# Two of the three products of a split matmul in one 512-wide matmul, with the bank's halves added on VectorE

**Profiler page.** One profiled execution on the slowest core, in us unless ns is written; L12 is line 12 of the kernel. 1 busy time (PEld: TensorE's weight loads), 2 busy tenths in 40 slices (PEclk: granted clock), 3 DMA queues, 4 the chain that ended last, 5 costly groups with the idle time before them and its releaser, 6 DMA issues. The chain is left out here.

```text
span 3565.5 us, 51338 instructions
## 1 busy us (share of the span) xinstructions
PE 3384.5 (95%) x21920; PEld 3095.3 (87%) x21920; DVE 2021.1 (57%) x2168; ACT 1465.6 (41%) x1545; POOL 197.3 (6%) x237
## 2 busy tenths in 40 slices
PE   7888998887999999999999989999999999999999
PEld 6676898887999999999987878779998899989997
DVE  5676589985454545454555554555545544444444
ACT  4554443433343433333333344544444433333332
POOL 0000003741000000000000000100000000000000
PEclk9898999998999999999999999999999999999999
DMA  5323444554555555555545544434455455555555
GB/s 193 142 102 111 177 158 162 167 191 175 213 189 213 189 212 189 211 187 210 187 183 216 189 173 148 168 128 147 166 178 189 161 182 181 187 197 180 189 181 173
DMA packets 103410, 632.27 MB, mean 177 GB/s; under 512 B 9872, under 2 KB 26896, under 8 KB 30608
## 3 DMA queue, kind: packets, MB, share of 16 engines
q1 hardware_dynamic: 103184, 629.00, 49.8%
HBM read 610.08 MB, written 18.87 MB: 176 GB/s over the span
## 5 line engine op out<-in xcount | busy, mean ns | idle before, releaser
L1700 DVE TENSOR_TENSOR w_lo<-w_raw,w_hi 128x2048 fp32r<-128x2048 f32 (+1 forms) x552 | 1262.4, 2289 | 1134.9 <-ACT w_hi L1372 1134.4
L1372 ACT ACTIVATE w_hi<-w_raw 128x2048 fp32r<-128x2048 f32 (+1 forms) x552 | 1051.6, 1907 | 687.6 <-PE bank L1241 502.3
L1239 PE MATMUL bank<-h_hi,w_hi 128*128 128x256 f32 x4480 | 1283.5, 286 | 14.5 <-DVE w_lo L1700 14.4
L1240 PE MATMUL bank<-h_lo,w_hi 128*128 128x256 f32 x4480 | 1275.6, 285 | 0.0
L1241 PE MATMUL bank<-h_hi,w_lo 128*128 128x256 f32 x4480 | 1274.9, 285 | 0.0
L1239 PEld LDWEIGHTS bank<-h_hi,w_hi 128*128 128x128 f32 x4480 | 868.2, 194 | 16.9 <-issue 10.2
L1240 PEld LDWEIGHTS bank<-h_lo,w_hi 128*128 128x128 f32 x4480 | 867.9, 194 | 0.4
L1241 PEld LDWEIGHTS bank<-h_hi,w_lo 128*128 128x128 f32 x4480 | 867.5, 194 | 0.0
L1239 PE MATMUL bank<-w_hi,hid_e_hi 128*128 128x512 f32 x896 | 349.5, 390 | 7.5 <-DVE w_lo L1700 7.5
L1240 PE MATMUL bank<-w_lo,hid_e_hi 128*128 128x512 f32 x896 | 349.1, 390 | 0.0
L1241 PE MATMUL bank<-w_hi,hid_e_lo 128*128 128x512 f32 x896 | 349.0, 390 | 0.0
(11 more groups left out here) (258 smaller groups left out, 2763.4 us busy)
## 6 DMA issues: line engine op xcount, KB each, us to landing
w_raw<-in_u_cols SPq DMA_DIRECT2D x128, 1024.0 KB, 4.8
w_raw<-in_v_rows SPq DMA_DIRECT2D x128, 1024.0 KB, 4.8
w_raw<-in_w_gu SPq DMA_DIRECT2D x88, 1024.0 KB, 4.8
w_raw<-in_w_down SPq DMA_DIRECT2D x44, 1024.0 KB, 4.8
w_raw<-in_w_gate SPq DMA_DIRECT2D x40, 1024.0 KB, 4.8
w_raw<-in_w_dil SPq DMA_DIRECT2D x24, 1024.0 KB, 4.8
w_raw<-in_w_out SPq DMA_DIRECT2D x16, 1024.0 KB, 4.8
w_raw<-in_w_pq SPq DMA_DIRECT2D x16, 1024.0 KB, 4.9
```

The costliest lines, as they stand in the source:

```text
L1239: e.matmul(out, st[0], mv[0], start=first, stop=False)
L1240: e.matmul(out, st[0], mv[1], start=False, stop=False)
L1372: e.activation(M.w_hi[p.i % N_SPLIT][:, 0:p.n], M.w_raw[p.i % N_RAW][:, 0:p.n], ACT.Copy).then_inc(a.sem("hi"), 1)
L1700: e.tensor_tensor(M.w_lo[s][:, 0:p.n], M.w_raw[r][:, 0:p.n], M.w_hi[s][:, 0:p.n].bitcast(F32), ALU.subtract).then_inc(v.sem("lo"), 1)
```

**Timings so far.**

| | before |
|---|---|
| time, median of 3 | 3566.16 us (3565.51 to 3567.79) |
| the profiled execution | 3567.26 us, span 3565.5 us |
| TensorE busy | 3384.5 us (95%), 21920 matmuls |
| VectorE busy | 2021.1 us (57%) |
| ScalarE busy | 1465.6 us (41%) |
| weight tiles in `gemm_cols` with 16 tiles to an output | 4480, each 3 matmuls 256 wide |
| splitting a chunk | ScalarE 1907 ns, VectorE 2289 ns, 552 chunks |
| a 1 MB chunk, from issue to landing | 4.8 us |
| mean granted TensorE clock | 0.977 of full |

**Reference program.**

```python
# first block: experts, 16384 of them, gates mostly zero
act = gelu(h @ u_emb.T)                 # 256 x 16384
...
# second block
g = sigmoid(gate + b_gate)              # gate: 256 x 4096, columns of h @ w_in
x = x + (g[:, :, 0] * y_a + g[:, :, 1] * y_b) @ w_o
gt, up = split(rms_norm_2(x, g_ffn) @ w_gate_up, 2)   # 2048 -> 2 x 5632
return x + (silu(gt) * up) @ w_down
```

**Modification.**

`h_hi` and `h_lo` become the two halves of one buffer `h_both`. In the expert product (parts 2 to 7 of 8), in both branch gates and in gate/up, `w_hi` meets both in one matmul with 2 x 256 moving columns, which fills a whole bank: hi x hi in its first half, hi x lo in its second. The third product is accumulated on the second half. VectorE then adds the halves into SBUF with a reduction over them, and ScalarE's function reads that sum in SBUF where it read the bank. The sigmoid of the first gate is taken in 16 pieces with its bias.

```diff
-        self.h_hi = at("h_hi", hhl, [P, KT, S], F32R)
-        self.h_lo = at("h_lo", hhl + 16 * KB, [P, KT, S], F32R)
+        self.h_both = at("h_both", hhl, [P, 2, KT, S], F32R)
+        self.h_hi, self.h_lo = self.h_both[:, 0], self.h_both[:, 1]
...
             ps = self.M.bank[bank][:, 0:S]
+            if both is not None:
+                ps = self.M.bank[bank][:].rearrange("p (h s) -> p s h", h=2)
...
-            m = three(M.bank[p.bank][:, 0:S], (M.w_hi[s][:, cut], M.w_lo[s][:, cut]),
-                      (p.hi[:, kt, :], p.lo[:, kt, :]), kt == 0, kt == p.tiles - 1)
+            if p.both is None:
+                m = three(M.bank[p.bank][:, 0:S], (M.w_hi[s][:, cut], M.w_lo[s][:, cut]),
+                          (p.hi[:, kt, :], p.lo[:, kt, :]), kt == 0, kt == p.tiles - 1)
+            else:
+                e.matmul(M.bank[p.bank][:], M.w_hi[s][:, cut], p.both[:, :, kt, :], start=kt == 0, stop=False)
+                m = e.matmul(M.bank[p.bank][:, S:2 * S], M.w_lo[s][:, cut], p.hi[:, kt, :], start=False,
+                             stop=kt == p.tiles - 1)
...
+    def take_u(k):            # VectorE
+        p, summed, free = k.info
+        if summed:
+            v.own()
+            v.wait_ge(*k.done)
+            for event in free:
+                v.wait_ge(*event)
+            e.tensor_reduce(M.acts[p % 2][:, k.n, :], k.ps, AX.X, ALU.add).then_inc(v.sem("main_v"), 1)
...
     def take_gu(k):           # VectorE
...
+            e.tensor_reduce(M.silu[s][:], k.ps, AX.X, ALU.add).then_inc(v.sem("gate_sum"), 1)
             return
-        i, s = k.n // 2, k.n // 2 % 4
         silu, _, rounded, _ = k.info
-        v.own()
-        v.wait_ge(*k.done)
+        e.tensor_reduce(M.up[:], k.ps, AX.X, ALU.add).then_inc(v.sem("up_sum"), 1)
+        v.own()
         v.wait_ge(*silu)
-        e.tensor_tensor(M.silu[s][:], k.ps, M.silu[s][:], ALU.mult).then_inc(v.sem("main_v"), 1)
+        e.tensor_tensor(M.silu[s][:], M.up[:], M.silu[s][:], ALU.mult).then_inc(v.sem("main_v"), 1)
```

More of the change, by code:

```diff
@@ L48 @@
 N_RAW, N_SPLIT, N_HOT = 2, 3, 16
+FUSED_FROM = 2
 COLS = [("conv_w", 4 * LT), ("conv_b", LT), ("fwd_ba", LT), ("fwd_bx", LT), ("fwd_lam", LT),
@@ L188, in __init__ @@
         self.silu = [at(f"silu_tmp{i}", o + 48 * KB + KB * i, [P, S]) for i in range(4)]
+        self.up = at("up_tmp", o + 52 * KB, [P, S])
         self.bank = [ctx.enter_context(nc.psum_tensor(f"bank{i}", [P, BANK], F32)) for i in range(8)]
@@ L211 @@
 Rows = namedtuple("Rows", "name i c0 k_here tiles banks free hi lo ready width marks takes")
-Cols = namedtuple("Cols", "name i j tiles bank free hi lo ready mark takes")
+Cols = namedtuple("Cols", "name i j tiles bank free hi lo both ready mark takes")
 Take = namedtuple("Take", "name n b ps done info")
@@ L246 @@
 FinalY = namedtuple("FinalY", "b ty r rooted ty_r mean")
-Sigmoid = namedtuple("Sigmoid", "done")
+Sigmoid = namedtuple("Sigmoid", "after done")
 class Att:
@@ L289 @@
     "dve": ("lo main_v flip_lo mean xn roped lru_half lru_done biased necked pt_v out_rows soft_v ylru lru_mean "
-            "ylru_lo att_rows routed best pick_begun picked hot1 hot2_v gated gate_lo x_final kr qr z_sum z_lo hid_lo"),
+            "g1_sum gate_sum up_sum ylru_lo att_rows routed best pick_begun picked hot1 hot2_v gated gate_lo x_final kr qr z_sum z_lo hid_lo"),
     "pool": "rooted lru_input hot2_g",
@@ L376, in gemm_rows, with gemm_cols @@
                 yield
-    def gemm_cols(self, name, hi, lo, ready, tiles, n_out, consume):
+    def gemm_cols(self, name, hi, lo, ready, tiles, n_out, consume, both=None):
         per = WCH // (P * tiles)
@@ L387, in gemm_cols @@
                 self.used[i] = mark
-            self.add(Cols(name, i, n % per, tiles, bank, free, hi, lo, ready, mark, takes))
+            self.add(Cols(name, i, n % per, tiles, bank, free, hi, lo, both, ready, mark, takes))
             ps = self.M.bank[bank][:, 0:S]
+            if both is not None:
+                ps = self.M.bank[bank][:].rearrange("p (h s) -> p s h", h=2)
             released, info = consume(n, ps, mark)
@@ L864, in u_products @@
         def u_products(p, gating):
+            both_halves = p >= FUSED_FROM
             def take_u(n, *rest):
@@ L869, in take_u @@
                 acts_done[p % 2].append(done)
-                return [done], (p, acts_free[p % 2])
+                if not both_halves:
+                    return [done], (p, None, acts_free[p % 2])
+                summed = self.event("main_v")
+                return [summed], (p, summed, acts_free[p % 2])
             next(gating, None)
             acts_done[p % 2] = []
-            for n, _ in enumerate(self.gemm_cols("u", M.h_hi, M.h_lo, f_ready, KT, PT, take_u)):
+            for n, _ in enumerate(self.gemm_cols("u", M.h_hi, M.h_lo, f_ready, KT, PT, take_u,
+                                                 both=M.h_both if both_halves else None)):
                 side.step()
@@ L1095, in take_g0 @@
             assert n < H2 or len(turned) == 8
-            g0.append(self.event("main_a"))
+            g0.append(self.event("main_v"))
             return [g0[n]], turned
@@ L1103, in second_mixer @@
         side.add(dil_flips(), rate=2)
-        side.beside(self.gemm_cols("g0", M.h_hi, M.h_lo, h_ready, KT, KT, take_g0))
+        side.beside(self.gemm_cols("g0", M.h_hi, M.h_lo, h_ready, KT, KT, take_g0, both=M.h_both))
         sig = self.event("sigmoid")
-        self.add(Sigmoid(sig))
+        self.add(Sigmoid(g0, sig))
         side.beside(self.gemm_cols("ya", M.om_hi, M.om_lo, om_ready, H2, KT, take_ya))
@@ L1116, in take_g1 @@
         def take_g1(n, *rest):
+            summed = self.event("g1_sum")
             g1.append(self.event("main_a"))
-            return [g1[n]], att_gone + dil_read
+            return [summed], att_gone + dil_read
         def take_yb(n, *rest):
@@ L1124, in take_yb @@
             return [read], (g1[n], h_free, summed, rounded)
-        side.beside(self.gemm_cols("g1", M.h_hi, M.h_lo, h_ready, KT, KT, take_g1))
+        side.beside(self.gemm_cols("g1", M.h_hi, M.h_lo, h_ready, KT, KT, take_g1, both=M.h_both))
         side.finish()
@@ L1149, in take_gu @@
                 if n % 2 == 0:
-                    silu[i] = self.event("main_a")
-                    return [silu[i]], silu_free[s]
-                read, rounded, split = self.event("main_v"), self.event("hid_hi"), self.event("hid_lo")
+                    summed, silu[i] = self.event("gate_sum"), self.event("main_a")
+                    return [summed], (summed, silu_free[s])
+                summed, read = self.event("up_sum"), self.event("main_v")
+                rounded, split = self.event("hid_hi"), self.event("hid_lo")
                 silu_free[s] = [split]
                 hid_ready.setdefault(i // 4, []).append(split)
-                return [read], (silu[i], read, rounded, hid_free)
-            for _ in self.gemm_cols("gu", M.h_hi, M.h_lo, f_ready, KT, 2 * tiles, take_gu):
+                return [summed], (silu[i], read, rounded, hid_free)
+            for _ in self.gemm_cols("gu", M.h_hi, M.h_lo, f_ready, KT, 2 * tiles, take_gu, both=M.h_both):
                 pass
@@ L1427, in take_u @@
     def take_u(k):
-        p, free = k.info
+        p, summed, free = k.info
+        acts = M.acts[p % 2][:, k.n, :]
         a.own()
+        if summed:
+            a.wait_ge(*summed)
+            e.activation(acts, acts, ACT.Gelu_apprx_tanh).then_inc(a.sem("main_a"), 1)
+            return
         a.wait_ge(*k.done)
@@ L1432, in take_u @@
             a.wait_ge(*event)
-        e.activation(M.acts[p % 2][:, k.n, :], k.ps, ACT.Gelu_apprx_tanh).then_inc(a.sem("main_a"), 1)
+        e.activation(acts, k.ps, ACT.Gelu_apprx_tanh).then_inc(a.sem("main_a"), 1)
     def take_v_last(k):
@@ L1491, in take_dil, with sigmoid, take_g1 @@
         squares(k, 128, 4)
-    def take_g0(k):
-        a.own()
[L1495 to L1511, removed]
+    def sigmoid(p):
+        for n in range(KT):
+            a.own()
+            a.wait_ge(*p.after[n])
+            cut = M.g_cols[:, n, :]
+            e.activation(cut, cut, ACT.Sigmoid, bias=M.col("b_gate_2", n)
+                         ).then_inc(a.sem("sigmoid" if n == KT - 1 else None), 1)
+    def take_g1(k):
+        cut = M.g1_cols[:, k.n, :]
+        a.own()
+        a.wait_ge("g1_sum", k.n + 1)
+        e.activation(cut, cut, ACT.Sigmoid, bias=M.col("b_gate_2", KT + k.n)).then_inc(a.sem("main_a"), 1)
     def take_yb(k):
@@ L1524, in take_gu @@
         if k.n % 2 == 0:
[L1525 to L1528, removed]
+            a.wait_ge(*k.info[0])
+            e.activation(M.silu[s][:], M.silu[s][:], ACT.Silu).then_inc(a.sem("main_a"), 1)
             return
@@ L1537, in scalar_program @@
             "v_last": take_v_last, "lat": take_lat, "kr": take_kr, "dv": take_dv, "uq": take_uq, "ukv": take_ukv,
-            "dil": take_dil, "g0": take_g0, "g1": take_g1, "yb": take_yb, "gu": take_gu}
```

(31 more changed lines are left out.)

**Outcome.** The edit hardly moved the run time (-0.15%).

The kernel takes 3562.09 us with the change (median of 20 runs, 3555.32 to 3569.81) against 3567.49 us without it (20 runs, 3564.90 to 3570.32). The ratio is 0.9985, 95% interval 0.9979 to 0.9991: a real gain, but of 5.4 us where 44 us were forecast.

What follows compares the result with a forecast made beforehand. It took the pace of TensorE's matmuls as the bound: 3456 x 0.0133 = 46 us saved, less 2 us lost at stage ends and in the gate stage, gives 44 us and 3522 us; range 3512 to 3546 us, 8 times in 10.

Steps and rivals of the forecast that it cites:

- 44 us were forecast: Whole kernel: 46 us saved on matmuls less 2 us lost at stage ends and in the gate stage, giving 3522 us.
- TensorE sets the time: Where the change acts: TensorE is busy for the whole 100 us feed-forward window, VectorE for 46.90 us of it.
- about 13 ns beyond its columns: TensorE's matmuls: each pays about 13 ns whatever its width, read from starts 0.120 us apart (256-wide) and 0.227 us (512-wide).
- The cost of the sum on VectorE: Per output tile, VectorE takes one reduction of 128 x 512 out of a bank, estimated at 0.6 to 0.7 us.
- so I expect TensorE not to wait: Weight preparation: ScalarE's next rounding is about 1 us later behind the reduction, but TensorE was expected not to wait.
- the lead of up to three chunks: Weight feed: weights are prepared up to three chunks ahead, which was to cover a delay of about 1 us.
- its way to the slower side: Reduction makes the weight feed late: 0.5 us on each of 216 chunks, 62 us lost, 3628 us; slower at all: 0.07.
- Its check of VectorE: For a pair of tiles, VectorE's work rises from 5.43 us to about 6.8 us of some 11.1 us.
- 13 ns saved per weight tile: Fused products: two matmuls at 0.347 us replace three at 0.360 us on 3,456 weight tiles, saving 46 us.
- a milder form: Fused matmul: a moving operand in two distant pieces starts more slowly and half the saving goes; no separate chance given.
- 6.8 us (512 x 0.0133) of the forecast: Branch gates: their 2 x 256 weight tiles, among the 3,456, were to save 0.0133 us each.

**Why the prediction missed.**

**What it had right.** In gate/up TensorE sets the time (busy for all of a 100 us window), and there a matmul costs about 13 ns beyond its columns, whatever its width (0.120 us at 256 wide, 0.227 at 512). Saving one of three is worth time: with the experts' product left as it was, and only gate/up and the branch gates fused, the kernel took 3550.8 us against 3567.4. The cost of the sum on VectorE was estimated at 0.6 to 0.7 us and measured 0.69 us. The Trainium skill, in "TensorE: Matmul & The Clock Gate", section "Wait — 56ns, not 53.3ns?", gives a fixed cost of about 2.5 ns per matmul at the full clock; the idea agrees with this trace, the size does not: 0.227 us at 512 columns and 0.120 us at 256 leave 13 ns here.

**The main cause of the outcome: the step "so I expect TensorE not to wait" failed, in the experts' stage.** The prediction took it that VectorE's new sum of the bank's halves delays the preparation of weights by about 1 us, and that the lead of up to three chunks hides this. But the sum stands between two engines that also prepare the weights. VectorE's part of the weights waits for ScalarE's, the sum stands behind it in VectorE's order, the gelu waits for the sum, and ScalarE's next rounding stands behind the gelu. The ring turns in 5.37 us a tile; with the gating in it (VectorE's multiplication of four tiles of activations with the experts' gates), four tiles take 24.1 us, and TensorE uses four chunks in 22.6 us. TensorE's waits for weights over that stage rose from 22.1 to 37.6 us, and the stage became 9.7 us longer instead of shorter. The proof is a run that did all the same work but let ScalarE apply each gelu one tile later: it took 3541.9 us, 20.2 us less than the change; the stage took 21.2 us less, and TensorE's waits in it fell to 20.7 us. The converse agrees: the sum added to matmuls that are left 256 wide (but for the first weight tile of each output) makes the same 24.1 us ring, the stage 10.6 us longer than before, and the kernel 11.7 us slower than before, at 3579.2 us. The prediction named this link as its way to the slower side, but as an even 0.5 us on all 216 chunks of the fused products, with a small chance; in truth it binds in the experts' stage, where the gating joins the ring, and not in gate/up (there TensorE stayed busy all of a 100 us window).

Its check of VectorE, 6.8 us of work in some 11.1 us for two tiles of gate/up, was sound and asked the wrong question. VectorE was busy 57% of the span before and 61% after. Not its load but its order, and ScalarE's, made the weights late. "Up to three chunks ahead" was a store, not a rate: at 24.1 against 22.6 us per four chunks it is used up within a part of sixteen tiles.

**The term that was mis-sized: 13 ns saved per weight tile.** A pair of matmuls 512 and 256 wide was to take 0.347 us, the sum of the distances in two even streams, in place of 0.360 us for three matmuls 256 wide. In the change's gate/up a pair took 0.3536 us, so about 6.6 ns were saved there. Over the whole kernel 598 of 3412 pairs counted ran at 0.347 us and the rest at 0.353 us, which makes about 3456 x 0.0067 + 598 x 0.0067 = 27 us, not 46. It isn't the moving operand in two distant pieces. The prediction had offered that as a milder form in which half the saving goes; the size was about met, by another mechanism, and that is luck: with hi and lo adjacent the time was 3561.2 us, no other than the change's 3562.1, and both paces appeared. With the third product widened to 512 the distance was an even 0.227 us (one run). So 512 and 256 columns in turn can cost more than each alone. They need not: every profile with the two in turn shows stretches of the same instructions at 0.347 us, and the pace changed only where TensorE had stopped or done other work. What picks it stays open.

**Where the time went.** The profiled executions differ by 3.0 us: 1.7 us were won ahead of the gating stretch, 9.7 lost in it, 0.1 lost up to the feed-forward, 10.1 won in gate/up and the down between, 1.0 behind it. The branch gates, with 512 of the 3456 weight tiles, so gave nothing, though 6.8 us (512 x 0.0133) of the forecast were theirs; TensorE's waits for the gates' columns were 6.8 us there and 5.7 before, and the rest was not followed. Counted by cause, of the 27 us of pace TensorE's longer waits for weights took 37.6 - 22.1 = 15.5 us. One of these waits, of 5.6 us, ended at 1851.4 us. It came when the experts' gates of the next part arrived late (VectorE stood 4.58 us for that transfer; it had stood 5.86 us for it before the change too, where TensorE's wait was 1.4 us). Behind it the granted clock was at half, 1.2 GHz, from 1850.3 to 1857.1 us, where it had been full, 2.4 GHz, before the change. Windows of that stretch, before and then after (last three columns: clock, DMA share, GB/s):

```profile
1850.30:1857.10 6.80, 5.18 (x23) 4.04 (x22) 5.46 (x3) 2.42 (x2) 0.00 (x0) 1.00 0.42 157
```

```profile
1850.30:1857.10 6.80, 5.66 (x13) 4.46 (x14) 5.01 (x4) 2.86 (x2) 0.00 (x0) 0.50 0.45 154
```

The same happened behind two more waits, from 1874.2 to 1877.6 and from 1969.8 to 1976.6 us; before the change there was one such stretch in these parts, from 1962.9 to 1966.3 us. That is 13.6 us more at half clock, and at most 7 us lost by an estimate (half of it). Of 27 us some 4 or 5 remain; the spans differ by 3.0 us, the medians by 5.4 us.

So even the direction was a near thing: the time came out a little faster because the saving in pace just outweighed a loss that the prediction had put at nothing.

**What to carry to other kernels.**

When an operation is moved to another engine, follow the order of both queues through it: two engines that are each half idle can form a ring whose turn is the sum of their work, and no busy share shows it. The cure may be free: with one instruction taken a tile later the experts' stage was 21 us shorter here. Compare the ring's turn, with everything that joins it now and then, with what the bound engine uses up; a lead of a few buffers only hides a difference for a while. And a pace read from even streams is a bound for a mixed one, to be measured before it is multiplied by thousands.

**What the runs showed of the hardware.**

- A pair of matmuls of 512 and 256 columns with their weight loads goes at 0.347 us or at 0.353 us at the full clock, with the same instructions. The pace held through every unbroken stream of pairs in four profiles and changed only where TensorE stopped or did other work. With hi and lo adjacent the first part of gate/up went at the one and the second at the other; in the change itself a wait of 1.28 us lay between the two. Even streams of 512 columns went at 0.227 us and of 256 at 0.120 us wherever they were read here. What picks the pace was not found.
- Whether the moving operand of a 512-wide float32r matmul is one piece of 2 KB or two of 1 KB that lie 16 KB apart made no difference to the time (3561.2 and 3562.1 us).
- Adding two halves of a bank into SBUF took VectorE 0.69 us (128 x 512 read), as long as adding 128 x 512 of a bank to `x` did (0.69 us).
